# Moving the low-word subtractions of nine weight panels from GpSimd to VectorE in a two-block transformer kernel

## The chip, the cores and the metric

The kernel runs on all 8 cores of one Trainium2 chip. Each core makes 64 of the 512 tokens of the output and recomputes what it needs of earlier tokens, so the cores don't exchange data. The metric is the device time of the slowest core in microseconds. Comparisons leave disturbed runs out.

## The reference

Two transformer blocks stand one behind the other, in float32, with 1024 features and 512 tokens. What matters of the first, whose matrices the change touches:

```python
def first_block(x, norm1_g, w_in, q_norm_g, k_norm_g, rpb, w_pool, pool_scale, w_out, norm2_g, w_gate, w_up, w_down):
    h = rms_norm(x, norm1_g)
    proj = h @ w_in                                  # 1024 -> q 512, k 512, v 512, u 512
    q, k = rms_norm(q, q_norm_g), rms_norm(k, k_norm_g)      # per head of 64
    a = neighbourhood_attention(q, k, v, rpb)        # 8 heads, window of 8 rows x 16 columns
    p = multiscale_pool(u, w_pool, pool_scale)       # moving means over 2, 4, 8, 16 tokens, 4 groups
    x = x + concatenate([a, p]) @ w_out
    h2 = rms_norm(x, norm2_g)
    return x + (silu(h2 @ w_gate) * (h2 @ w_up)) @ w_down
```

The second block (sliding window attention beside a gated convolution, then a feed-forward part with a convolution) and the final norm follow on the same weight stream. The change doesn't touch them.

## The kernel before, in words

All weights come as one stream of panels of 16 blocks of 128 x 128 (128 partitions x 2048 columns, 1 MB each), loaded by SP's queue into a ring of slots. Panels 0 to 44 belong to the first block: 0 and 1 are the keys' weights, 2 and 3 the queries', 4 and 5 the values', 6 and 7 the pool's input `u`, 8 to 11 the output matrix `out1`, 12 to 33 `ffn1`, 34 to 44 `down1` (`SPLIT1` is 45).

In the first block each float32 product is made of three products of a shorter format. A panel is split in two tiles: `w_hi`, a rounded copy that ScalarE makes (L1168), and `w_lo`, the rest `panel - w_hi`. The split is done in two pieces, the first 9 blocks (1152 columns, `DVE_BLOCKS`) and the last 7 (896 columns, called the tail here). Three such pairs of tiles are in use in turn (`PARTS`). VectorE subtracts the first piece (`low_first`, L1490) and raises `lo_first`; the tail is subtracted either by GpSimd (`low_part` under `block.gpsimd`, L538) or by VectorE (`low_rest`), which raise `lo_rest`. Which engine does it is the list `BY_VECTOR`. TensorE waits for `lo_first` and `lo_rest` ahead of the blocks that it uses (`parts`), and SP waits for both before it loads another panel into the slot.

There is no scheduler: the order on each engine is that of the code, and the engines run in step by semaphores. In time:

1. Keys (panels 0, 1), then the queries' tiles, then the first five steps of the values. Meanwhile ScalarE and VectorE take the keys (`key_squares`, `sum_keys`, `scale_keys` at L1546), the queries (`take_queries`, L1554 and L1556) and norm the queries (`norm_queries`, L1485 and L1571). TensorE transposes the keys (`turn_keys`, L682) and ScalarE copies them (L1145). Panels 3 to 6 are split here. The first scores (L771) need the first query norm.
2. Sixteen units of attention (`for u in range(UNITS + LAG)`): TensorE makes scores (L771), VectorE adds the bias and finds the row's least negated score (`negated_scores`, L1612), ScalarE takes the exponential (L1292), VectorE divides by the sum (L1622), TensorE transposes (L780), ScalarE copies (L1300) and TensorE makes outputs of four units (L794). Beside them TensorE goes on with the values and with `u`. Panels 7 to 10 are split here, each piece in a unit that `SPLIT_AT` names: ScalarE's two pieces in two units, one behind the other, and VectorE's `low_part` one unit behind the first of them.
3. GpSimd makes the pool's moving sums from `u` (L555, L562, L565), TensorE multiplies them by the pool's weights (L831), and VectorE makes the low part of the result (L1516).
4. `out1`, with the residual on VectorE (L1665, L1667) and the parts of the next norm; panels 11 to 14 are split here. From here on, VectorE does both pieces of panel 12 and of all later ones. Then `ffn1`, `down1` and the second block, in which TensorE takes the weights as they are.

Of the kernel before, what the change touches and what calls it, by code (L numbers as in the profile page):

```python
# [57 lines left out]
PER_PANEL = 16  # L58
PANEL = PER_PANEL * P
SLOTS = 3  # L60
PARTS = 3
# [6 lines left out]
def offsets(parts):  # L68

    first, at = {}, 0  # L70
    for name, n in parts:
        first[name] = at
        at += n
    return first, at
# [6 lines left out]
FIRST, BLOCKS = offsets([("k", 4 * KC), ("q", 4 * KC), ("v", 4 * KC), ("u", 4 * KC), ("out1", KC * KC),  # L81
                         ("ffn1", 2 * FC * KC), ("down1", FC * KC), ("k2", KC), ("v2", KC),
                         ("quads", 32 * KC), ("mix", 8 * KC), ("out2", KC * KC),
                         ("ffn2", 2 * FC * KC), ("down2", FC * KC)])
# [49 lines left out]
SPLIT1 = FIRST["k2"] // PER_PANEL  # L134
# [74 lines left out]
RING = ring_places()  # L209


BY_VECTOR = [*range(FIRST["ffn1"] // PER_PANEL, SPLIT1)]


def pieces(name):
# [12 lines left out]
def two_blocks(nc):  # L228
# [188 lines left out]
    def of_panel(i):  # L417
        return slot(RING[i][0])

    def wait_panel(engine, i):  # L420
        s, _, uses = RING[i]
        engine.wait_ge(w_landed[s], 16 * (uses + 1))
# [8 lines left out]
    def bits(ap):  # L431

        return ap.bitcast(F32)
# [25 lines left out]
    with es, nc.Block() as block:  # L459
# [70 lines left out]
        @block.gpsimd  # L530
        def _(pool):
            for i, value in enumerate((EPS1, EPS2, HD * EPS1)):
                pool.memset(eps[:, i:i + 1], value).then_inc(eps_ready, 1)
            def low_part(i):

                pool.wait_ge(hi_done, 2 * i + 2)
                c = slice(DVE_BLOCKS * P, PANEL)
                pool.tensor_tensor(w_lo[:, i % PARTS, c], of_panel(i)[:, c], bits(w_hi[:, i % PARTS, c]),  # L538
                                   ALU.subtract).then_inc(lo_rest, 1)

            for i in range(PARTS):
                low_part(i)
            first_out = FIRST["out1"] // PER_PANEL
            for i in range(PARTS, first_out):
                low_part(i)

            pool.wait_ge(pool_landed, 32)
            steps = 0
            for t, g in enumerate(GROUPS):
                pool.wait_ge(taken, U_TILE[t] + 1)  # L550
                src, n = u_in[:, t, :], WPAD
                for i in range(g + 1):
                    n -= 1 << i
                    to = sums[:, i % 2, :]
                    pool.tensor_tensor(to[:, 0:n], src[:, 0:n], src[:, 1 << i:(1 << i) + n], ALU.add)\  # L555
                        .then_inc(pool_step, 1)
                    steps += 1
                    pool.wait_ge(pool_step, steps)
                    src = to
                first = PAD - (1 << g)  # L560
                mean = sums[:, (g + 1) % 2, 0:WIN]
                pool.tensor_tensor(mean, src[:, first:first + WIN], pool_d[:, g, :], ALU.mult).then_inc(pool_step, 1)  # L562
                steps += 1
                pool.wait_ge(pool_step, steps)
                pool.tensor_tensor(pool_d[:, g, :], mean, u_in[:, t, PAD:PAD + WIN], ALU.subtract)\  # L565
                    .then_inc(pool_in, 1)
                pool.wait_ge(pool_in, t + 1)
                if t == 0:
                    low_part(first_out)
            for i in range(first_out + 1, SPLIT1):  # L570
                if i not in BY_VECTOR:
                    low_part(i)

            pool.wait_ge(mm_done, TILE["down1"] + KC)
            for h in range(2):
                pool.tensor_tensor(both_halves[:, h * OWN:(h + 1) * OWN], ident[:, 0:OWN], ident[:, OWN:P], ALU.add)\
                    .then_inc(paired, 1)
# [565 lines left out]
        def _(act):  # L1143
# [67 lines left out]
            def token_root(name):  # L1211

                act.wait_ge(token_sums, TOKEN_STEP[name] + 1)
                cols = pieces(name)
                if all(rows == P for rows, _, _ in cols):
                    cols = [(P, None, slice(cols[0][2].start, cols[-1][2].stop))]
                for rows, _, c in cols:
                    ins = root(rs_col[0:rows, c], ps[0:rows, TURN_BANK, c], 0)
                ins.then_inc(token_rooted, 1)
# [228 lines left out]
        def _(dve):  # L1448
# [44 lines left out]
            def low_first(i):  # L1493
                dve.wait_ge(hi_done, 2 * i + 1)
                low_words(i, slice(0, DVE_BLOCKS * P) if i else FIRST_PARTS[1]).then_inc(lo_first, 1)

            def low_rest(i):

                if i - 1 not in BY_VECTOR:
                    dve.wait_ge(lo_rest, i)  # L1500
                dve.wait_ge(hi_done, 2 * i + 2)
                low_words(i, slice(DVE_BLOCKS * P, PANEL)).then_inc(lo_rest, 1)

            def low_part(i):
                low_first(i)
                if i in BY_VECTOR:
                    low_rest(i)
# [485 lines left out]
```

## Time and profile before

| what | value |
|---|---|
| timed runs | 476.98, 483.22, 483.61 us, median 483.22 |
| profiled execution | 476.59 us, span of its slowest core 474.8 us |
| spans of the eight cores | 470.1 to 474.8 us |
| busy on the slowest core | TensorE 93%, VectorE 57%, ScalarE 46%, GpSimd 9% of the span |

The profiled execution lies at the low end of the timed runs. The difference of 1.8 us between its time and the span is what lies around the span. A time line starts at the span's begin; an instruction's row gives its start, its length, its line in the code, what it writes and reads, and in brackets how long its engine had been idle and what ended that.

### The profile page before, as it was taken

Reading aid. Unit: us, or ns where it says so; the run is one execution under the profiler, and the core shown is the slowest. Engines: PE = TensorE matmul, PEld = TensorE weight load, DVE = VectorE, ACT = ScalarE, POOL = GpSimd, SP = SyncE. Lnnn points to the kernel's source line nnn. Section 1 sums busy time; section 2 is a strip of 40 time slices with the busy share of each in tenths; the row PEclk is TensorE's granted clock in tenths of the full one; section 3 lists DMA queues with packets and bytes.
Section 4 is the critical chain, followed back from the end, with each engine's and each line's share of the span. In section 5 each row is a group of like instructions: output and inputs, shape, how many; then the busy total and the mean of one; then the engine's idle time right before and its main releaser. Section 6 shows DMA issues by size and latency. Waiting matters only on the chain.

```text
span 474.8 us, 7243 instructions; the slowest of 8 cores (470.1 to 474.8 us)
## 1 busy us (share of the span) xinstructions
PE 441.9 (93%) x2826; PEld 315.2 (66%) x2826; DVE 268.7 (57%) x530; ACT 218.6 (46%) x425; POOL 42.2 (9%) x39
## 2 busy tenths in 40 slices
PE   1996989998958999999999999999999999999994
PEld 1886857777958999999999999823224333333531
DVE  1687877596593998888885665301353123333320
ACT  3689643576474867676663644301333023111210
POOL 0322420077400000000000000000000000000000
PEclk9997899998988999999999999999999999999998
DMA  7986240432799779766655375599999999999960
GB/s 188 354 268 218 100 167 0 123 113 89 233 315 336 268 262 319 262 237 213 246 197 211 138 271 215 197 337 337 344 342 351 341 346 322 324 344 346 335 232 22
DMA packets 18093, 117.11 MB, mean 247 GB/s; under 512 B 2439, under 2 KB 3017, under 8 KB 4681
## 3 DMA queue, kind: packets, MB, share of 16 engines
q1 hardware_dynamic: 18061, 116.66, 72.2%
q8 instruction: 22, 0.36, 0.3%
q14 instruction: 10, 0.08, 0.1%
HBM read 116.39 MB, written 0.26 MB: 246 GB/s over the span
## 4 chain that ended last, share of the span: by engine, by line
PE 79%; DVE 8%; ACT 6%; DMA 2%; issue 2%; SPq 1%; DVEq 0%; ACTq 0%
PE ps L613 25%; PE ps L900 17%; PE ps L614 11%; PE ps L904 9%; PE ps L694 4%; PE ps L1133 4%; DMA ring<-weights 2%; DVE w_lo L1490 2%; ACT w_hi L1168 2%; PE ps L908 2%; PE ps L794 1%; PE ps L771 1%; DVE sum_sq L1473 1%; SPq L492 1%; PE ps L780 1%
## 5 line engine op out<-in xcount | busy, mean ns | idle before, releaser
L613 PE MATMUL ps<-h1s,w_hi 128*128 128x388 f32 x352 | 106.3, 372 | 6.3 <-DVE x L1667 4.9
L614 PE MATMUL ps<-h1s,w_lo 128*128 128x194 f32 x352 | 90.6, 257 | 0.0
L613 PEld LDWEIGHTS ps<-h1s,w_hi 128*128 128x128 f32 x352 | 68.1, 193 | 6.7 <-DVE x L1667 5.1
L614 PEld LDWEIGHTS ps<-h1s,w_lo 128*128 128x128 f32 x352 | 69.0, 196 | 0.0
L1490 DVE TENSOR_TENSOR w_lo<-ring,w_hi 128x1152 fp32r<-128x1152 f32 (+2 forms) x38 | 48.7, 1292 | 5.6 <-ACT w_hi L1168 5.4
L1168 ACT ACTIVATE w_hi<-ring 128x896 fp32r<-128x896 f32 (+2 forms) x50 | 50.9, 1043 | 1.3 <-DMA ring<-weights 1.2
L613 PE MATMUL ps<-g,w_hi 128*128 128x388 f32 x176 | 50.9, 362 | 0.0
L1490 DVE TENSOR_TENSOR w_lo<-late_ring,w_hi 128x1152 fp32r<-128x1152 f32 (+1 forms) x40 | 48.1, 1220 | 1.7 <-ACT w_hi L1168 1.7
L614 PE MATMUL ps<-g,w_lo 128*128 128x194 f32 x176 | 44.3, 252 | 0.0
L1168 ACT ACTIVATE w_hi<-late_ring 128x1152 fp32r<-128x1152 f32 (+1 forms) x40 | 41.2, 1050 | 0.0
L538 POOL TENSOR_TENSOR w_lo<-ring,w_hi 128x896 fp32r<-128x896 f32 x12 | 28.1, 2345 | 82.0 <-ACT w_hi L1168 81.9
L614 PEld LDWEIGHTS ps<-g,w_lo 128*128 128x128 f32 x176 | 33.6, 191 | 0.0
L613 PEld LDWEIGHTS ps<-g,w_hi 128*128 128x128 f32 x176 | 33.1, 188 | 0.0
L667 PE MATMUL ps<-w_hi,hks 128*128 128x512 f32 x64 | 21.8, 418 | 10.0 <-DVE w_lo L1524 10.0
L1292 ACT ACTIVATE probs<-probs,neg_max 96x384 f32<-96x384 f32 (+2 forms) x24 | 13.5, 564 | 26.7 <-DVE neg_max L1612 26.7
L613 PE MATMUL ps<-hws,w_hi 128*128 128x388 f32 (+1 forms) x64 | 23.5, 420 | 0.0
L1249 ACT ACTIVATE low<-ps 128x194 f32<-128x194 f32 (+1 forms) x24 | 7.7, 328 | 33.8 <-PE ps L614 29.5
L694 PE MATMUL ps<-w_hi,hks 128*128 128x512 f32 x64 | 23.0, 413 | 0.0
L667 PEld LDWEIGHTS ps<-w_hi,hks 128*128 128x128 f32 x64 | 12.8, 200 | 13.1 <-DVE w_lo L1524 10.0
L1809 DVE COPY f_in<-ps 128x8 f32<-128x8 f32 (+1 forms) x12 | 1.4, 161 | 34.9 <-PE ps L908 34.9
L613 PE MATMUL ps<-mix,w_hi 128*128 128x388 f32 x64 | 19.7, 375 | 0.0
L1691 DVE TENSOR_TENSOR f_in<-ps,low 128x388 f32<-128x388 f32 x22 | 12.3, 561 | 12.0 <-PE ps L614 12.0
(244 smaller groups left out, 745.7 us busy)
## 6 DMA issues: line engine op xcount, KB each, us to landing
late_ring<-weights SPq DMA_DIRECT2D x40, 1024.0 KB, 10.9
ring<-weights SPq DMA_DIRECT2D x36, 1024.0 KB, 8.0
more_ring<-weights SPq DMA_DIRECT2D x23, 1024.0 KB, 22.9
last_slot<-weights SPq DMA_DIRECT2D x3, 1024.0 KB, 23.1
xk<-x_keys SPq DMA_DIRECT2D x3, 512.0 KB, 9.5
quad_tok<-quad_bias SPq DMA_DIRECT2D x1, 1536.0 KB, 11.2
bias<-rel_bias SPq DMA_DIRECT2D x1, 1470.0 KB
bias_late<-rel_bias SPq DMA_DIRECT2D x1, 882.0 KB
```

The source lines that it names most:

```text
L538: pool.tensor_tensor(w_lo[:, i % PARTS, c], of_panel(i)[:, c], bits(w_hi[:, i % PARTS, c]), ALU.subtract).then_inc(lo_rest, 1)
L613: pe.matmul(out[:, 0:2 * n], w_hi[:, slot, c], x, start=start, stop=False)
L614: return pe.matmul(out[:, 0:n], w_lo[:, slot, c], x[:, 0, :], start=False, stop=stop)
L667: ins = pe.matmul(bank(TILE["k"] + i), hks[:, k, e, t], w[:, slot, c], start=k == 0 and j == 0, stop=k == KC - 1 and j == 2)
L694: ins = pe.matmul(bank(n), hks[:, k, e, t], w[:, slot, c], start=k == 0 and j == 0, stop=k == KC - 1 and j == 2)
L900: return pe.matmul(ps[i * OWN:(i + 1) * OWN, b, 0:w.shape[-1]], x, w, start=start, stop=stop)
L904: return pe.matmul(ps[i * QUARTER:(i + 1) * QUARTER, b, 0:w.shape[-1]], x, w, start=start, stop=stop)
L1133: ins = pe.matmul(half_of_output(half), g2[:, f, :], weight(FIRST["down2"] + KC * f + 4 * half, 4), start=False, stop=f == FC - 1)
L1168: act.activation(w_hi[:, i % PARTS, c], of_panel(i)[:, c], ACT.Copy).then_inc(hi_done, 1)
L1292: act.activation(p, p, ACT.Exp, scale=-1.0, bias=neg_max[0:n, u % 4:u % 4 + 1], accum_out=exp_sum[0:n, u % 4:u % 4 + 1]).then_inc(done, 1)
L1490: return dve.tensor_tensor(w_lo[:, i % PARTS, c], of_panel(i)[:, c], bits(w_hi[:, i % PARTS, c]), ALU.subtract)
L1691: dve.tensor_tensor(x, banks(n, HIGH), low[:, HALVES[n] % 2, :, 0:WIN], ALU.add).then_inc(taken, 1)
```

## The change

The list `BY_VECTOR` begins with panel 3 (`PARTS`) in place of panel 12. GpSimd keeps the tails of panels 0 to 2 and the pool's sums; its calls for panels 3 to 11 are taken out. VectorE's `low_part` then calls `low_rest` right behind `low_first` for these nine panels. `low_rest` waits for ScalarE's second piece, and for panel 3, the first in the list, for GpSimd's tail of panel 2.

```diff
-BY_VECTOR = [*range(FIRST["ffn1"] // PER_PANEL, SPLIT1)]
+BY_VECTOR = [*range(PARTS, SPLIT1)]
...
             for i in range(PARTS):
                 low_part(i)
-            first_out = FIRST["out1"] // PER_PANEL
-            for i in range(PARTS, first_out):
-                low_part(i)
 
             pool.wait_ge(pool_landed, 32)
...
                 pool.wait_ge(pool_in, t + 1)
-                if t == 0:
-                    low_part(first_out)
-            for i in range(first_out + 1, SPLIT1):
-                if i not in BY_VECTOR:
-                    low_part(i)
```

With the eight lines fewer, L1490 of the kernel before is L1482 after, L1485 is L1477, L1516 is L1508, L1554 and L1556 are L1546 and L1548, L1571 is L1563.

On VectorE, before the first scores, from the key scalings to the first query norm. Before:

```order
L1546 TENSOR_TENSOR k_tok<-k_tok,k_factor 128x512 x4
L1490 TENSOR_TENSOR w_lo<-ring,w_hi 128x1152
L1554 TENSOR_TENSOR q_raw<-ps,low 128x194
...
L1490 TENSOR_TENSOR w_lo<-ring,w_hi 128x1152
L1485 RECIPROCAL sum_sq<-sum_sq 128x194
L1571 SCALAR_TENSOR_TENSOR q<-q_raw,vec,sum_sq 128x96
```

And in the changed kernel, the same place on VectorE:

```order
L1538 TENSOR_TENSOR k_tok<-k_tok,k_factor 128x512 x4
L1482 TENSOR_TENSOR w_lo<-ring,w_hi 128x1152
L1482 TENSOR_TENSOR w_lo<-ring,w_hi 128x896
L1546 TENSOR_TENSOR q_raw<-ps,low 128x194
...
L1482 TENSOR_TENSOR w_lo<-ring,w_hi 128x1152
L1482 TENSOR_TENSOR w_lo<-ring,w_hi 128x896
L1477 RECIPROCAL sum_sq<-sum_sq 128x194
L1563 SCALAR_TENSOR_TENSOR q<-q_raw,vec,sum_sq 128x96
```

The tail of panel 4 now stands ahead of the query tiles, and that of panel 6 ahead of the query norm.

On VectorE, behind the last unit of attention: the last `u` tile, panel 10 and the low parts of the pool's results. Before:

```order
L1554 TENSOR_TENSOR u_in<-ps,low 128x210
L1556 TENSOR_TENSOR u_in<-u_in,rs_w 128x210
...
L1490 TENSOR_TENSOR w_lo<-ring,w_hi 128x1152
L1516 SCALAR_TENSOR_TENSOR mix<-ps,vec,mix 128x194 x4
L1630 TENSOR_TENSOR mix<-ps,mix 128x3x32
```

And in the changed kernel:

```order
L1546 TENSOR_TENSOR u_in<-ps,low 128x210
L1548 TENSOR_TENSOR u_in<-u_in,rs_w 128x210
...
L1482 TENSOR_TENSOR w_lo<-ring,w_hi 128x1152
L1482 TENSOR_TENSOR w_lo<-ring,w_hi 128x896
L1508 SCALAR_TENSOR_TENSOR mix<-ps,vec,mix 128x194 x4
L1622 TENSOR_TENSOR mix<-ps,mix 128x3x32
```

The tail of panel 10 stands between its first piece and the pool's low parts.

## Rows read from the trace of the kernel before

**Rows 1.** The chain's shares of the span by engine (page).
```profile
PE 79%; DVE 8%; ACT 6%; DMA 2%; issue 2%; SPq 1%; DVEq 0%; ACTq 0%
```

**Rows 2.** Groups by shape: GpSimd; VectorE 0 to 60; VectorE 60 to 145 us.
```profile
L538 POOL TENSOR_TENSOR w_lo<-ring,w_hi 128x896 fp32r<-128x896 f32 x12 | 28.1, 2345 | 82.0 <-ACT w_hi L1168 81.9
...
L1490 DVE TENSOR_TENSOR w_lo<-ring,w_hi 128x1152 fp32r<-128x1152 f32 x6 | 8.1, 1356 | 3.5 <-ACT w_hi L1168 3.4
...
L1490 DVE TENSOR_TENSOR w_lo<-ring,w_hi 128x896 fp32r<-128x896 f32 x1 | 1.1, 1083 | 0.0
```

**Rows 3.** Chain that ended last, 55 to 61 us: start, length, what.
```profile
55.56 0.66 PE ps L682 x4
...
56.24 0.69 ACT k L1145 x2
...
58.01 1.06 ACT w_hi L1168
...
59.17 1.36 DVE w_lo L1490
```

**Rows 4.** Lines L1546, L1571: shortest, median, longest ns.
```profile
L1546 DVE TENSOR_TENSOR k_tok<-k_tok,k_factor x4: 685/689/2592, 46.0 to 47.8; 128x512 f32<-128x512 f32 x4
...
L1571 DVE SCALAR_TENSOR_TENSOR q<-q_raw,vec,sum_sq x6: 209/312/689, 61.9 to 68.7; 128x96 f32<-128x96 f32 x4, 128x2 f32<-128x2 f32 x2
```

**Rows 5.** Timeline of GpSimd: start, length, engine, line, operation.
```profile
47.58 2.30 POOL L538 TENSOR_TENSOR w_lo<-ring,w_hi 128x896 fp32r<-128x896 f32 x1 [5.21 <-ACT w_hi L1168]
...
94.30 2.13 POOL L538 TENSOR_TENSOR w_lo<-ring,w_hi 128x896 fp32r<-128x896 f32 x1 [31.82 <-ACT w_hi L1168]
...
115.53 1.59 POOL L565 TENSOR_TENSOR pool_d<-sums,u_in 128x194 f32<-128x194 f32 x1
```

**Rows 6.** Waits of VectorE: total us, times, longest.
```profile
DVE k_factor L1541 <- ACT sq L1228: 2.1, 4, 0.6
```

**Rows 7.** Timeline of VectorE.
```profile
53.59 0.36 DVE L1556 TENSOR_TENSOR q_raw<-q_raw,rs_w 128x194 f32<-128x194 f32 x1
...
55.65 1.86 DVE L1556 TENSOR_TENSOR q_raw<-q_raw,rs_w 128x194 f32<-128x194 f32 x1
...
94.52 0.56 DVE L1612 CUSTOM_DVE_ANT_0 probs<-ps,bias_late 98x384 f32<-98x384 f32 x1 [1.69 <-DMA bias_late<-rel_bias]
...
95.19 1.45 DVE L1622 TENSOR_SCALAR probs<-probs,inv_sum 96x384 f32<-96x384 f32 x1
...
97.23 0.42 DVE L1622 TENSOR_SCALAR probs<-probs,inv_sum 98x384 f32<-98x384 f32 x1
...
103.96 2.76 DVE L1490 TENSOR_TENSOR w_lo<-ring,w_hi 128x1152 fp32r<-128x1152 f32 x1
...
127.82 1.90 DVE L1667 TENSOR_TENSOR x<-x,low 128x194 f32<-128x194 f32 x1
```

**Rows 8.** Timeline of TensorE, four starts behind waits.
```profile
39.07 0.53 PE L708 MATMUL ps<-mats,v 128*128 128x1 f32 x4 [1.64 <-DVE v L1584]
...
63.06 0.89 PE L771 MATMUL ps<-k,q 64*96 64x384 f32 x4 [0.86 <-DVE q L1571]
...
108.38 2.12 PE L794 MATMUL ps<-pt,v 128*64 128x96 f32 x24 [2.30 <-ACT pt L1300]
...
117.22 0.57 PE L831 MATMUL ps<-pool_d,w_pool 128*128 128x194 f32 x2 [0.67 <-DVE mix L1516]
```

**Rows 9.** Windows: length, busy PE to POOL; PEclk; DMA share; GB/s.
```profile
40.70:50.70 10.00, 7.63 (x31) 7.28 (x29) 7.90 (x12) 6.80 (x14) 3.97 (x2) 0.50 0.29 110
...
64.00:105.00 41.00, 41.00 (x251) 31.29 (x252) 30.15 (x83) 20.39 (x53) 8.16 (x8) 1.00 0.30 94
...
154.00:334.00 180.00, 179.77 (x1230) 160.21 (x1234) 117.90 (x184) 95.38 (x160) 0.60 (x2) 1.00 0.70 248
```

**Rows 10.** Timeline of ScalarE, second pieces of panels 7 and 9.
```profile
93.28 0.95 ACT L1168 ACTIVATE w_hi<-ring 128x896 fp32r<-128x896 f32 x1
...
104.15 0.96 ACT L1168 ACTIVATE w_hi<-ring 128x896 fp32r<-128x896 f32 x1
```

## The prediction

> **What bounds the kernel now.** I read the page first, then the chain of waits, then timelines of the stretches that the change touches. 79% of the chain is TensorE's own work [rows 1], so the time is the sum of TensorE's work and of the places where it waits for another engine. From 64 to 105 us and again from 154 to 334 us it is busy without a gap [rows 9], and what is lost ahead of such a stretch is not won back in it. GpSimd is not the bound anywhere: its twelve tail subtractions take 28.1 us in all and it waited 82 us for ScalarE's high words ahead of them [rows 2]. So the change counts in the places where the chain leaves TensorE and runs through VectorE: 57 to 63 us, 98 to 108 us, 114 to 118 us, and 124 to 140 us, all before 154 us.
>
> **What the change moves.** Nine subtractions (the last 896 columns of panels 3 to 11) leave GpSimd, where one takes 2345 ns on average, and go to VectorE, where one such subtraction already stands in the stretch and takes 1083 ns [rows 2]. The bill on VectorE is 9 x 1.083 = 9.75 us. Nothing is made or dropped, no DMA is added. VectorE is in order, so each new subtraction holds back all that is queued behind it, and it also waits for ScalarE's second piece of the panel, which until now only GpSimd waited for.
>
> **What comes back.** Several of VectorE's instructions are long only while GpSimd subtracts. Of the four key scalings three take about 0.69 us and one 2.592 [rows 4], and this last one starts at 47.84 during GpSimd's subtraction of 47.58 to 49.88 [rows 5]: 1.90 us. The same reading gives 1.50 at 55.65 (1.86 for an instruction that takes 0.36 at 53.59), 0.38 at 61.91 (689 ns where the median is 312) [rows 4], 1.03 at 95.19 (1.45 for one that takes 0.42 at 97.23, while GpSimd subtracts from 94.30 on), 1.40 at 103.96 (2.76 for 1.356) and 1.54 at 127.82 (1.90 for an addition of 194 columns, 0.36) [rows 2, 4, 5, 7]. The sum is 7.75 us, 2.0 less than the bill. Which of the two counts is settled place by place. Had the long instructions another cause, nothing would come back: with panels 4 and 6 at 0.9 + 1.08, panels 7 to 9 at 0.8 + 2 x 1.08 + 0.7, panel 10 at 1.05 and panel 11 at 1.08, by the steps below, that is +7.8, the upper bound of the sum.
>
> The Trainium skill ("SBUF — State Buffer", section "SBUF: two separate sides") says that VectorE with two SBUF inputs and GpSimd share a port pair under an exclusive lock: who starts first keeps it for the whole instruction. By that rule all 7.75 us vanish with the nine subtractions. The lengths above agree with it.
>
> **Panel 3, at 39 us.** VectorE next takes the key sums, four times waiting for ScalarE, 2.1 us in all and 0.6 at the longest [rows 6]. The first three waits take up the 1.08. If that cover were gone it would cost 1.08. Taken: 0.
>
> **Panels 4 and 5, 50 to 57 us.** Panel 4's subtraction adds 1.08 ahead of the query tiles, and the key scalings ahead of it lose 1.90, so the query tiles come some 0.8 earlier. This doesn't show: the chain runs through TensorE's transposes at 55.56, then ScalarE at 56.24 [rows 3]. Panel 5's 1.08 falls where VectorE loses 1.50 of stall and waits for ScalarE anyway. Taken: 0 for both. Without the 1.90, panel 4 would delay ScalarE by nearly 1.
>
> **Panel 6, at 59 us.** The chain is ScalarE's high words at 58.01, VectorE's low words at 59.17 to 60.53, then the reciprocal and the query norm, then the first scores of TensorE at 63.06 [rows 3, 8]. The tail now stands between: +1.08. GpSimd's subtraction there goes, and with it the 0.38. Sum: +0.70, all on the path, since TensorE has no gap after 64 us.
>
> **Panels 7 to 9, 92 to 108 us.** Panel 7's tail waits for ScalarE's second piece (93.28 + 0.95 = 94.23) [rows 10] and ends at 95.3; the next score row had started at 94.52 after a wait for the late bias [rows 7], so +0.8, and the 1.03 comes back just behind it. Panels 8 and 9 add 1.08 each and 1.40 comes back. On VectorE alone this is 0.8 - 1.03 + 1.08 + 1.08 - 1.40 = +0.5. But ScalarE's exponentials start later with the later score rows, and with them its second pieces of panels 8 and 9 (the one of panel 9 stood at 104.15 with 0.96) [rows 10]; VectorE must now wait for both, which I put at 0.4 and 0.3 by following both engines in order. Sum +1.2, between +0.5 (no such wait) and +1.7 (one of GpSimd's sums of 0.5 gets in between). It reaches TensorE through the last score rows, the exponentials and the copies, for which TensorE idles 2.30 before 108.38 [rows 8].
>
> **Panel 10, at 115 us.** VectorE subtracts the low words and then makes the low part of the pool's first product, on which TensorE waits 0.67 before 117.22 [rows 8]. Its last pool product at 117.22 and the outputs behind it wait for this and for GpSimd's last difference, which took 1.59 at 115.53 [rows 5] because VectorE was subtracting. Both now stand behind one more tail: +1.05. If GpSimd gets in between the two pieces it is 0.5 more, on VectorE's side. Behind it TensorE has its work ready, so this counts in full.
>
> **Panel 11, at 126 us.** The tail adds 1.08 and the residual at 127.82 loses 1.54: -0.45, on the chain.
>
> **Queues.** SP starts the load of a slot's next panel when both pieces of the old panel are subtracted. The tails of panels 8 to 10 follow their first pieces at once, where GpSimd was still busy with the pool at 115.53 [rows 5], so no load starts late; that of panel 7 starts later by 1.0 (the tail of panel 4 ends at some 50.9 in place of 49.88), and panel 7 is not split before 91. Taken: 0. GpSimd's own sums of the pool lose a subtraction ahead of them and gain VectorE's as neighbours.
>
> **Sum.** 0.70 + 1.2 + 1.05 - 0.45 = +2.5 us, on the profiled execution 476.6 + 2.5 = 479.1. The three timed runs are 476.98, 483.22 and 483.61, so the profiled one lies at the low end of them. On the median 483.2 the forecast is 485.7, 0.5% up. From no change, 2% (9.7 us) is about what a measurement of this kernel can tell.
>
> **Rivals.**
> *The returned waits win.* The tails fall into waits of VectorE (it waits for ScalarE or the bias at most of these places) and only what is returned on the chain counts: -0.38 - 1.40 - 1.54 = -3.3, hence 473.3 on the profiled execution and 479.9 on the median. For it speaks that 7.75 of the 9.75 come back; against it that at 59.17 and 117.22 VectorE's own instructions are what the chain waits for [rows 3, 8]. By the rule of the Trainium skill on the port pair ("SBUF — State Buffer"), above, nothing more than these waits can come back. Chance 0.12.
> *More contention.* The tails make VectorE's subtractions stand in pairs next to GpSimd's sums, and each pair costs one more sum of 0.5 in three places, while nothing returns at 103.96 because the sums move under that subtraction: 2.5 + 1.5 + 1.4 = +5.4, 482.0 and 488.6. Chance 0.14.
> *The clock, slower.* TensorE waited 1.64 us before 39.07 [rows 8], and from 40.7 to 50.7 it was granted 0.50 of its speed, 1.2 GHz [rows 9]. The wait before 63.06 grows from 0.86 to some 1.6 by my sum. If that drops the clock again, ten such microseconds fall into the gapless stretch behind 64 us, where half the speed costs some 5 us; a second fall of the same length behind the wait at 108 costs up to 5 more there. With both, 2.5 + 5 + 5 = +12.5, 489.1 and 495.7; it is over 2% as soon as the two together pass 7.2. Against it: behind the wait of 0.86 the clock stayed at 1.00 [rows 8, 9], and behind the wait of 2.30 before 108.38 a fall would be no news, as that wait stands before the change too. Chance of this 0.08.
> That the change doesn't do what it says can be left out: the order on VectorE has the nine subtractions and GpSimd's lacks them.
>
> **How the numbers follow.** The forecast, from +1 (panels 7 to 9 at their low end, and panel 10 with a third of its cover) to +4 (their high end and one more sum), has 0.66. The range goes from below the low runs with the first rival's gain partly counted (476) to the median with the second rival's price (490.5); outside are the slower case and half of the first rival's. Faster by over 2% would need -9.7, more than all waits that come back on VectorE: 0.02. Slower by over 2% is the clock case: 0.08. Within 2%: 0.90.
>
> **What the profile after would show.** Nine more subtractions of 1.08 on VectorE and none of its other instructions at two or three times their length, but for some beside the pool's sums; the first scores about 0.7 later, the outputs before 110 about 1.9 later in all, the last pool product about 3 later, TensorE's gapless stretch from 156 to 157. I would be wrong if the key scaling stays long (then panel 4 costs 1), if the first scores come no later, or if the granted clock falls between 64 and 105 us.

## The result, and the profile after

The changed kernel took 479.50 us (median of 20 runs), the kernel before 480.89 in the 20 runs beside them. The ratio of the comparable runs is **1.0053, interval 1.0028 to 1.0078**, or +2.5 us (+1.3 to +3.7). Run again in another job, the same kernel gave 1.0014 (0.9999 to 1.0028), or +0.7 us. Three of the sixteen runs behind the first ratio (483.54, 483.72 and 483.74 us), like the first profile and the runs that the ratios leave out, have cores at a granted clock of 0.93 or less over the whole span; without these three the first difference is +1.6 us (478.70 on average against 477.08 in the ten runs before that lie below 480).

The forecast was +2.5 and a time within 2% of no change. The time is within 2%, and the change is slower, as forecast; that the first ratio reads +2.5 too is chance, as the terms of the sum below show.

The rows are those of the second job (profiled execution 477.52 us, slowest core 7 with a span of 475.7). Core 7 differs from core 3 in one point that matters below, so both are shown. The chain by engine on core 7, against [rows 1]:

```profile
PE 77%; DVE 8%; ACT 7%; DMA 3%; issue 3%; SPq 1%; DVEq 0%; ACTq 0%
```

Groups on core 3 (GpSimd; VectorE from 0 to 60 us, then from 60 to 145 us), against [rows 2]:

```profile
L538 POOL TENSOR_TENSOR w_lo<-ring,w_hi 128x896 fp32r<-128x896 f32 x3 | 7.0, 2337 | 26.0 <-ACT w_hi L1160 26.0
...
L1482 DVE TENSOR_TENSOR w_lo<-ring,w_hi 128x896 fp32r<-128x896 f32 x4 | 4.3, 1084 | 0.0
...
L1482 DVE TENSOR_TENSOR w_lo<-ring,w_hi 128x896 fp32r<-128x896 f32 x7 | 8.3, 1191 | 1.8 <-ACT w_hi L1160 1.8
```

GpSimd is left with three of twelve subtractions, and VectorE has them at 1084 ns where GpSimd had nothing to do, and at 1191 on average from 60 us on, where two of them stand beside the pool's sums. The four key scalings and the query norms, shortest, median and longest ns on core 3, against [rows 4]:

```profile
L1538 DVE TENSOR_TENSOR k_tok<-k_tok,k_factor x4: 683/684/691, 45.9 to 47.7; 128x512 f32<-128x512 f32 x4
...
L1563 DVE SCALAR_TENSOR_TENSOR q<-q_raw,vec,sum_sq x6: 214/314/319, 61.8 to 68.2; 128x96 f32<-128x96 f32 x4, 128x2 f32<-128x2 f32 x2
```

The 2592 and the 689 ns are gone. To see what that is worth, the span of each core is cut at the same events: the first key scaling, the first scores, the third and the fourth outputs of attention (`ps<-pt,v`), the first `ffn1` product, the first addition of `ffn1`. The start differs from core to core by 2 to 5 us in one execution; the stages behind it are alike within 0.1 us on most cores. The last stage but one is 12.0 to 13.6 us in all kernels but the first experiment, where two cores had 10.6, and from there to the end every core has 321.2 to 321.4. Lengths in us, read from the timelines of all eight cores of one execution each:

| kernel | to first scores | to third outputs | to fourth outputs | to first `ffn1` product |
|---|---|---|---|---|
| before | 17.03 (17.09, 17.16 on two cores) | 45.30 | 7.97 on three cores, 8.98 to 9.40 on five | 22.36 |
| after | 16.69 on four cores, 17.47 to 17.98 on four | 46.52 | 8.70 on five cores, 9.78 to 10.10 on three | 21.82 |

The chain of waits shows the first column, on core 3 and then on core 7 (start, length, what), against [rows 3]:

```profile
53.78 0.70 PE ps L686 x3
...
54.49 0.67 PE ps L674 x4
55.19 0.69 ACT k L1137 x2
...
58.12 2.36 DVE w_lo L1482 x2
60.48 1.29 DVE sum_sq L1477
...
61.79 0.69 DVE q L1563 x3
...
62.57 0.89 PE ps L763 x4
```

```profile
54.55 0.70 PE ps L686 x3
55.25 0.45 PE ps L674 x4
...
58.65 2.36 DVE w_lo L1482 x2
61.01 1.29 DVE sum_sq L1477
62.30 0.02 issue
62.32 0.69 DVE q L1563 x3
...
63.11 0.89 PE ps L763 x4
```

On both the low words now take 2.36 where [rows 3] have 1.36. What differs is when TensorE gets to the last key transposes: on core 3 at 54.49, 8.61 behind the first key scaling (45.88); on core 7 the timeline has them 9.96 behind its own (45.13). Over the 8 us from the first key scaling, TensorE is busy throughout and only its clock differs (columns as in [rows 9]; core 3, then core 7):

```profile
45.88:53.88 8.00, 8.00 (x46) 7.77 (x46) 7.79 (x13) 4.62 (x10) 0.00 (x0) 0.79 0.27 91
```

```profile
45.13:53.13 8.00, 8.00 (x37) 7.96 (x37) 7.79 (x13) 4.52 (x9) 0.00 (x0) 0.62 0.22 67
```

In slices of 1 us the clock is 0.50 for some 3 us on core 3 and for 6 us on core 7. Below, a fall of some 3 us is called short and one of 6 us or more long (on the other two cores with late scores, 2 and 4, it began 6 us ahead of the first key scaling and lasted some 10). Before the change a core with the same 0.79 was no faster than 9.51 to the same transposes, since there they waited for ScalarE's key copies, which stand behind VectorE's query tiles. This is TensorE of core 3 before:

```profile
53.56 1.23 PE L682 MATMUL ps<-mats,k_tok 128*128 128x128 f32 x8 [0.91 <-ACT k L1145]
```

The stage with panels 7 to 9 and the pool's, on TensorE of core 3 after, against [rows 8]:

```profile
96.53 1.41 PE L786 MATMUL ps<-pt,v 128*64 128x96 f32 x24 [0.40 <-ACT pt L1292]
...
102.53 0.45 PE L772 MATMUL ps<-mats,probs 98*128 98x98 f32 x3 [0.51 <-ACT pt L1292]
...
109.10 1.41 PE L786 MATMUL ps<-pt,v 128*64 128x96 f32 x24 [2.40 <-ACT pt L1292]
...
116.58 0.57 PE L823 MATMUL ps<-pool_d,w_pool 128*128 128x194 f32 x2 [0.67 <-issue]
117.81 1.44 PE L786 MATMUL ps<-pt,v 128*64 128x96 f32 x24 [0.66 <-DVE mix L1508]
```

The waits of 0.40, 0.51 and 2.40 stand where [rows 8] have 2.30 alone. TensorE's gapless stretch of [rows 9] has gaps now: 40.09 us busy from 64 to 105, where it was 41.00. VectorE and GpSimd on the same core (timeline), against [rows 5, 7]:

```profile
93.77 1.09 DVE L1482 TENSOR_TENSOR w_lo<-ring,w_hi 128x896 fp32r<-128x896 f32 x1 [1.43 <-ACT w_hi L1160]
...
99.78 1.09 DVE L1482 TENSOR_TENSOR w_lo<-ring,w_hi 128x896 fp32r<-128x896 f32 x1 [0.32 <-ACT w_hi L1160]
...
104.64 2.79 DVE L1482 TENSOR_TENSOR w_lo<-ring,w_hi 128x1152 fp32r<-128x1152 f32 x2
...
114.52 2.90 DVE L1482 TENSOR_TENSOR w_lo<-ring,w_hi 128x1152 fp32r<-128x1152 f32 x2 [0.48 <-ACT w_hi L1160]
...
117.35 1.39 DVE L1508 SCALAR_TENSOR_TENSOR mix<-ps,vec,mix 128x194 fp32r<-128x194 f32 x4
...
128.92 0.36 DVE L1659 TENSOR_TENSOR x<-x,low 128x194 f32<-128x194 f32 x1
```

```profile
98.32 3.62 POOL L552 TENSOR_TENSOR sums<-sums 128x207 f32<-128x207 f32 x3
...
104.96 2.86 POOL L552 TENSOR_TENSOR sums<-sums 128x207 f32<-128x207 f32 x2
...
114.88 1.59 POOL L562 TENSOR_TENSOR pool_d<-sums,u_in 128x194 f32<-128x194 f32 x1
```

Both pieces of a panel would take 1.36 + 1.08 = 2.44; at 104.64 and 114.52 they took 0.35 and 0.46 more, as one of GpSimd's operations got in. GpSimd's sums are longer: 2.86 and 3.62 for two and three that take some 0.53 each alone, where the kernel before has 1.13 and 2.82 for the same two and three (core 1).

### The profile page after: what moved, and what is told of

Its sections match the earlier page's. It is cut to its first block, busy times and chain, and to the rows that moved or that the text cites. A ratio compares the mean times of both kernels' runs of the same rounds, so it can differ in the third digit from the quotient of the medians.

```text
span 484.7 us, 7243 instructions; the slowest of 8 cores (473.5 to 484.7 us)
## 1 busy us (share of the span) xinstructions
PE 456.4 (94%) x2826; PEld 328.4 (68%) x2826; DVE 270.9 (56%) x539; ACT 218.9 (45%) x425; POOL 22.4 (5%) x30
## 4 chain that ended last, share of the span: by engine, by line
PE 79%; DVE 8%; ACT 6%; DMA 3%; issue 3%; SPq 1%; DVEq 0%; ACTq 0%
PE ps L605 25%; PE ps L892 16%; PE ps L606 11%; PE ps L896 8%; PE ps L686 5%; PE ps L1125 4%; DMA ring<-weights 3%; ACT w_hi L1160 2%; DVE w_lo L1482 2%; PE ps L900 2%; PE ps L786 1%; PE ps L763 1%; DVE sum_sq L1465 1%; SPq L489 1%; PE ps L772 1%
## 5 line engine op out<-in xcount | busy, mean ns | idle before, releaser
L605 PE MATMUL ps<-h1s,w_hi 128*128 128x388 f32 x352 | 108.3, 378 | 3.7 <-DVE x L1659 2.4
L605 PEld LDWEIGHTS ps<-h1s,w_hi 128*128 128x128 f32 x352 | 69.8, 198 | 4.1 <-DVE x L1659 2.7
L606 PEld LDWEIGHTS ps<-h1s,w_lo 128*128 128x128 f32 x352 | 70.9, 202 | 0.0
L1482 DVE TENSOR_TENSOR w_lo<-ring,w_hi 128x1152 fp32r<-128x1152 f32 (+2 forms) x47 | 57.4, 1243 | 12.4 <-ACT w_hi L1160 12.3
L1482 DVE TENSOR_TENSOR w_lo<-late_ring,w_hi 128x1152 fp32r<-128x1152 f32 (+1 forms) x40 | 48.1, 1218 | 1.7 <-ACT w_hi L1160 1.7
L659 PE MATMUL ps<-w_hi,hks 128*128 128x512 f32 x64 | 23.8, 452 | 9.6 <-DVE w_lo L1516 9.6
L686 PE MATMUL ps<-w_hi,hks 128*128 128x512 f32 x64 | 25.4, 453 | 0.0
L605 PE MATMUL ps<-hws,w_hi 128*128 128x388 f32 (+1 forms) x64 | 25.1, 444 | 0.0
L659 PEld LDWEIGHTS ps<-w_hi,hks 128*128 128x128 f32 x64 | 14.6, 228 | 12.9 <-DVE w_lo L1516 9.6
L605 PE MATMUL ps<-mix,w_hi 128*128 128x388 f32 x64 | 22.1, 412 | 0.0
L1239 ACT ACTIVATE low<-ps 128x388 f32<-128x388 f32 x22 | 10.8, 493 | 19.6 <-PE ps L606 19.6
## 6 DMA issues: line engine op xcount, KB each, us to landing
quad_tok<-quad_bias SPq DMA_DIRECT2D x1, 1536.0 KB, 10.6
```

Of the source, the lines that this page charges most:

```text
L605: pe.matmul(out[:, 0:2 * n], w_hi[:, slot, c], x, start=start, stop=False)
L606: return pe.matmul(out[:, 0:n], w_lo[:, slot, c], x[:, 0, :], start=False, stop=stop)
L659: ins = pe.matmul(bank(TILE["k"] + i), hks[:, k, e, t], w[:, slot, c], start=k == 0 and j == 0, stop=k == KC - 1 and j == 2)
L686: ins = pe.matmul(bank(n), hks[:, k, e, t], w[:, slot, c], start=k == 0 and j == 0, stop=k == KC - 1 and j == 2)
L1239: act.activation(low[:, t % 2, :, 0:w], banks(n, LOW), ACT.Copy).then_inc(low_ready, 1)
L1482: return dve.tensor_tensor(w_lo[:, i % PARTS, c], of_panel(i)[:, c], bits(w_hi[:, i % PARTS, c]), ALU.subtract)
```

## The experiments

The theory: VectorE and GpSimd exclude each other for these operations, so a moved tail returns its wait, and what the move costs is only where VectorE's tail stands ahead of something that TensorE waits for. The main rival: the moved subtractions cost their 1.08 each and nothing is returned. Each kernel is compared with the kernel before on the same chip in the same job.

**GpSimd subtracts almost nothing.** From the fourth panel on it makes 2 of the tail's 896 columns and leaves out 894.

```diff
-                c = slice(DVE_BLOCKS * P, PANEL)
+                c = slice(DVE_BLOCKS * P, PANEL if i < PARTS else DVE_BLOCKS * P + 2)
```

> GpSimd subtracts only 2 columns of the tails of panels 3 to 11 and leaves out the other 894; VectorE is as in the kernel before. Theory A (VectorE's long instructions are waits for GpSimd's subtractions): the key scaling of 2.59 takes 0.69, the query tile at 1.86 takes 0.36, the residual at 1.90 takes 0.36. From the first key scaling to the first scores (17.03 before) 1.3 to 1.5 less, from there to the third outputs (45.30) 0.5 to 1.4 less, to the fourth outputs unchanged, from there to the first ffn1 product (22.36) 1.5 less; in all 3.3 to 4.4 less. Theory B (they are long for another cause): no length changes, 0. Theory C (the time of this kernel moves by the granted clock alone): no stage is shorter at the same clock.

Ratio 0.9886 (0.9848 to 0.9924). In us of the stages: first scores after 14.87 to 15.66 on four cores and 16.58 to 16.97 on four, then 43.66 (six cores), 7.97 (all eight) and 20.83. GpSimd's groups and VectorE's key scalings:

```profile
L538 POOL TENSOR_TENSOR w_lo<-ring,w_hi 128x896 fp32r<-128x896 f32 x3 | 7.0, 2340 | 26.9 <-ACT w_hi L1168 26.9
L538 POOL TENSOR_TENSOR w_lo<-ring,w_hi 128x2 fp32r<-128x2 f32 x9 | 3.8, 431 | 66.8 <-ACT w_hi L1168 66.7
...
L1546 DVE TENSOR_TENSOR k_tok<-k_tok,k_factor x4: 683/685/692, 46.7 to 48.5; 128x512 f32<-128x512 f32 x4
```

So GpSimd's long subtractions hold back 1.4 us or more ahead of the scores on cores with a short fall of the clock, 1.64 in the units and 1.53 in `out1`; the prediction had put 0.38, 1.40 and 1.54 of the returned waits on the chain there. The 1.64 is more than the 0.5 to 1.4 expected of this run, and the longer fourth outputs of five cores before (8.98 to 9.40) are gone with it.

**One group of panels after the other.** The list alone decides; the other edits, not all of them shown, keep GpSimd's calls and the order of the counts in step.

```diff
-BY_VECTOR = [*range(FIRST["ffn1"] // PER_PANEL, SPLIT1)]
+BY_VECTOR = [3, 4, 5, *range(FIRST["ffn1"] // PER_PANEL, SPLIT1)]
...
+                if i - 1 in BY_VECTOR:
+                    pool.wait_ge(lo_rest, i)
...
-                low_part(i)
+                if i not in BY_VECTOR:
+                    low_part(i)
```

Panels 3 to 5:

> Only panels 3, 4 and 5 go to VectorE. Theory A, by the prediction's steps: 0. Theory A as the changed kernel's trace reads: the returned 1.90 is on the chain, so from the first key scaling to the first scores 1.0 to 1.1 less than 17.03, all else unchanged. Theory B: about 1 more, panel 4's tail on the chain.

With panel 6 too:

> Panels 3 to 6 go to VectorE. Theory A as the changed kernel's trace reads: from the first key scaling to the first scores 16.68, 0.35 less than before and 0.7 more than with panels 3 to 5 alone (bill 1.08, return 0.38); by the prediction's steps 17.7. All later stages unchanged. Theory B: 19.

With 7, 8 and 9 too:

> Panels 3 to 9 go to VectorE. Theory A: from the first scores to the third outputs 46.5 (45.30 before), and the stages behind it as before: 7.97 without a fall of the clock, then 22.36. Theory B: 47.3 or more in the first of these, nothing returned. Theory C: differences only in the stages with a fall of the clock.

Panel 11 alone:

> Only panel 11's tail goes to VectorE. Theory A: from the fourth outputs to the first ffn1 product 21.82 (22.36 before), every stage ahead as before; ratio 0.999. A theory that the return doesn't count there expects 23.4.

| kernel | ratio (interval) | to first scores, short fall (others) | third | fourth, short | `ffn1` |
|---|---|---|---|---|---|
| 3 to 5 | 0.9993 (0.9975, 1.0012) | 16.12 (16.72, 17.34) | 45.3 | 7.97 | 22.36 |
| 3 to 6 | 1.0022 (0.9996, 1.0048) | 16.68 (17.75, 17.96) | 45.36 | 7.97 | 22.36 |
| 3 to 9 | 1.0039 (1.0020, 1.0057) | 16.68 (17.38 to 17.76) | 46.53 | 7.96 | 22.36 |
| 11 | 0.9989 (0.9972, 1.0006) | 17.03 (17.21) | 45.30 | 7.97 | 21.83 |

The steps come apart and add up: -0.91 for panels 3 to 5 on cores with a short fall, +0.56 for panel 6, +1.17 for 7 to 9, nothing on the pool's stage until panel 10 is moved too (8.70 in the changed kernel, so +0.73), and -0.53 for panel 11. The rival falls with panels 3 to 5 and with panel 11, where a moved tail shortens its stage. In whole times one step is at the edge of what the runs tell (panels 3 to 5 alone can't be told from no change); the stages are what tells them.

**The changed kernel again**, on the chip of the next two kernels:

> The changed kernel once more, for a profile of all cores at a full clock. From the first key scaling to the first scores 16.68 on cores where TensorE's query tiles ran at full clock and some 17.7 where they ran at half; then 46.5; then 8.71 without a fall of the clock; then 21.82.

Its stages and rows are those of the section above.

**The tails on VectorE, but later.** The changed kernel with the second piece of four panels behind what TensorE waits for.

```diff
+LATE = {6, 8, 9, 10}
...
-                if i in BY_VECTOR:
+                if i in BY_VECTOR and i not in LATE:
                     low_rest(i)
...
+                if u == 1:
+                    low_rest(6)
+                if u == UNITS:
+                    low_rest(8)
+                    low_rest(9)
...
             attention_low(3)
+            low_rest(10)
```

> All nine tails on VectorE as in the change, but four of them later in VectorE's order, where it waits: panel 6's behind the second query norm, those of 8 and 9 behind the last division of the sixteen units, panel 10's behind the last attention outputs. Theory A: from the first key scaling to the first scores 15.7 to 16.9 (16.7 to 17.8 in the change), to the third outputs 43.9 to 44.6 (46.5), to the fourth outputs 7.97 to 8.2 without a fall of the clock (8.71), to the first ffn1 product 21.82 as in the change; 2.5 to 3 less than before, 4 to 5 less than the change, ratio to before 0.994. A theory that VectorE's added busy time as such costs (2.0 net) expects the change's time.

Ratio 0.9959 (0.9944 to 0.9975). First scores after 15.87 (16.58 to 17.13 on five cores), third outputs 43.75, `ffn1` 21.83 (one core 23.38: core 6 was granted 0.66 from 115 to 120 us, behind a wait of 1.69 before its last pool product, where core 0 had 1.00 behind a wait of 1.68). But the fourth outputs took 9.75, where 7.97 to 8.2 was expected.

**Also panel 10's first piece later.** ScalarE's two pieces and VectorE's first piece follow it behind the pool.

```diff
-SPLIT_AT = {at + piece: (_i, piece) for at, _i in zip((8, 10, 12, 17), _panels)
+SPLIT_AT = {at + piece: (_i, piece) for at, _i in zip((8, 10, 12), _panels)
...
             attention_high(3)
+            high_part(10, 0)
+            high_part(10, 1)
...
             attention_low(3)
+            low_first(10)
             low_rest(10)
```

> As late, and all of panel 10's split, ScalarE's two pieces too, stands behind the last attention outputs, where both engines wait for TensorE. Theory A: from the third to the fourth outputs 7.0 to 7.3 in place of 7.97, the rest as in late; ratio to before 0.992. If the panel's split comes too late there, TensorE waits for it in out1 and the next stage is longer than 21.82.

Ratio 0.9943 (0.9921 to 0.9965); on most cores 15.88, 43.74 and 21.82, but 8.74 to the fourth outputs where 7.0 to 7.3 was expected. The same miss of 1.5. VectorE, GpSimd and TensorE of core 0 there:

```profile
105.83 2.08 DVE L1485 TENSOR_TENSOR w_lo<-ring,w_hi 128x896 fp32r<-128x896 f32 x2
...
105.77 2.53 POOL L553 TENSOR_TENSOR sums<-sums 128x207 f32<-128x207 f32 x1
...
111.66 0.57 PE L824 MATMUL ps<-pool_d,w_pool 128*128 128x194 f32 x2 [0.69 <-DVE mix L1511]
```

One of GpSimd's sums took 2.53, some 2.0 too long, just while VectorE made the tails of 8 and 9 back to back. The last difference of the pool ended at 111.56, and TensorE's last pool product started at 111.66. (The row names VectorE, but in the code this product waits for `pool_in`, which GpSimd raises with that difference, and for a tile that VectorE had taken well before.) Either this (A) or VectorE's own delay of its last `u` tile (B) made the stage long. Two kernels part them: panel 9's tail behind the pool's low parts, where GpSimd is done, and the same tail ahead of them, where VectorE waited for ScalarE but GpSimd still summed.

```diff
                 if u == UNITS:
                     low_rest(8)
-                    low_rest(9)
...
+            low_rest(9)
             attention_low(3)
```

> As the second moved version (late10), but panel 9's tail is taken from behind the last division and stands behind the low parts of the pool's results, ahead of the last outputs' low part; panel 8's tail stays behind the last division. What is tested is why the stage from the third to the fourth outputs took 8.74 us there where 7.0 to 7.3 was expected. Theory A (the two tails of 8 and 9 keep GpSimd out of the pool's sums: one sum took 2.53 us at 105.77 under the pair, and the last pool product waits for GpSimd): with one tail of 1.08 ahead that sum takes some 1.45, the stage 7.66, and the out1 stage stays within 0.2 of 21.82, since VectorE waits 0.99 for ScalarE where the tail now stands. Scores 15.9 and third outputs 43.7 as before. Ratio to the kernel before about 0.992. Theory B (the two tails only delay VectorE's own last u tile, 107.83): the u tile comes 0.9 earlier and the stage is 7.8, the same on this kernel; the companion run with the tail in VectorE's wait ahead of the pool's low parts tells the two apart.

> As late_9p, but panel 9's tail stands right ahead of the low parts of the pool's results, where VectorE waited 0.65, 1.01 and 0.83 us for ScalarE in the late10 run while GpSimd was still making the last sums (it ended at 111.56). Theory A (the lock on GpSimd counts): one of GpSimd's last operations is held 0.5 to 1.1 longer, the stage from the third to the fourth outputs is 8.2 to 8.8. Theory B (VectorE's own time counts): the tail falls into VectorE's waits and the stage is as in late_9p, about 7.7 to 7.9. Out1 stage 21.82 by both.

The fourth outputs came after **7.67** (7.66 to 7.69 on all cores) in the first and **8.51** (8.50 to 8.52) in the second. GpSimd of the first, then VectorE and GpSimd of the second (core 0):

```profile
107.79 1.53 POOL L553 TENSOR_TENSOR sums<-sums 128x207 f32<-128x207 f32 x1
...
110.70 0.54 POOL L553 TENSOR_TENSOR sums<-u_in 128x209 f32<-128x209 f32 x1
```

```profile
109.12 1.08 DVE L1485 TENSOR_TENSOR w_lo<-ring,w_hi 128x896 fp32r<-128x896 f32 x1
...
109.22 1.38 POOL L553 TENSOR_TENSOR sums<-u_in 128x209 f32<-128x209 f32 x1
```

The sum that took 0.54 in the first took 1.38 in the second, under the tail at 109.12: 0.84 of wait, and the stage is 0.84 longer, though VectorE had time to spare. That is A. The other stages are the same in both on most cores (15.88, 43.74, 21.83). Ratios 0.9892 (0.9843 to 0.9940) and 0.9907 (0.9873 to 0.9941), which the whole times alone would not part; the first is the best of all kernels that do the whole work, with the stages at -1.15, -1.56, -0.30 and -0.53 against before, or -3.5 us on a core with a short fall of the clock.

## Why the prediction held, and where its steps did not

Term by term, forecast against the stages on cores with a short fall:

| step | forecast | measured |
|---|---|---|
| panel 3 | 0 | 0 |
| panels 4 and 5 | 0 | -0.91 (up to +0.4 with a long fall) |
| panel 6 | +0.70 | +0.56 |
| panels 7 to 9 | +1.2 | +1.22 |
| panel 10 | +1.05 | +0.73 |
| panel 11 | -0.45 | -0.54 |
| sum | +2.5 | +1.06 |

**Panel 3.** Right: from VectorE's low words of this panel to the first key scaling it is 6.94 to 6.99 us in the changed kernel and 6.96 to 6.98 before, so the waits for ScalarE took up the 1.08.

**Panels 4 and 5: this step failed.** The prediction said that the 0.8 gained by the query tiles "doesn't show", because the chain runs through TensorE's transposes. That was read from one core, the slowest, on which a fall of the clock had made TensorE itself just as late (0.50 from 40.7 to 50.7, [rows 9]). On core 3 the transposes waited 0.91 for ScalarE's copies behind VectorE (four more cores had them 9.51 to 9.52 behind the first scaling as well, with TensorE idle ahead of them), and this wait came back. Where the fall lasted 6 us the gain is lost and more: before, cores with such a fall lost hardly anything, since their transposes would have waited anyway (17.09 and 17.16 on cores 0 and 6); after, nothing covers the slow products. Four of eight cores were longer than before (17.47 to 17.98 against 17.03), and the slowest core sets the time. So with a long fall the sum is +1.06 + (17.98 - 16.69) = +2.35, without it +1.06. The measured +1.6 lies between these, and the interval of the +0.7 (0.0 to +1.3) holds the lower one; the mean over all eight cores' spans grew by 0.96 us in that job. How often a long fall met the slowest core in the timed runs isn't shown. That the total of +2.5 was met is therefore chance: this step was off by 0.9 on one kind of core and by 0.4 the other way on the other.

**Panel 6.** The place and the sign were right. On the chain the low words grow by 1.00, the norm gives back 0.37 (0.38 by [rows 4]) and the reciprocal 0.07: +0.56.

**Panels 7 to 9.** Right in size, in part by luck. The mechanism came: ScalarE's exponentials and second pieces slide behind later score rows, and TensorE waits for its copies. Of the two waits of VectorE for ScalarE that the prediction put at 0.4 and 0.3, the one for panel 8 is 0.32, and the one for panel 9 isn't there. TensorE waits at two more places than forecast, 0.40 before 96.53 and 0.51 before 102.53, and hardly longer before the outputs (2.40 for 2.30). Of the 1.40 returned at 103.96 only 1.05 came, since a sum got in; this 0.35 stands in place of the missing 0.3.

**Panel 10: the wait was misread.** The prediction had the last pool product and the outputs behind it wait for VectorE's first low part and for GpSimd's last difference, had both come one tail later, and counted 1.05 in full. These are TensorE, GpSimd and VectorE before, on core 4, whose clock there is 1.00:

```profile
115.80 0.57 PE L831 MATMUL ps<-pool_d,w_pool 128*128 128x194 f32 x2 [0.67 <-DVE mix L1516]
```

```profile
114.11 1.59 POOL L565 TENSOR_TENSOR pool_d<-sums,u_in 128x194 f32<-128x194 f32 x1
```

```profile
115.28 1.07 DVE L1516 SCALAR_TENSOR_TENSOR mix<-ps,vec,mix 128x194 fp32r<-128x194 f32 x3
```

GpSimd's difference ended at 115.70, 0.10 ahead of the product. After the change it ended at 116.47, 0.11 ahead of the product at 116.58, and VectorE's first low part came later than that, at 117.35. So the product waits for GpSimd and not for VectorE, and counted from the third outputs it starts after 7.47 or 7.48 us in both kernels: the tail didn't delay it. What waits for VectorE is the fourth outputs, whose bank the first low part sets free. That part starts 1.30 later, after 8.25 in place of 6.95 from the third outputs, as GpSimd did get in between the two pieces (2.90, where the one piece before took 1.50). But before the change it had ended 0.60 ahead of the outputs at 116.30, and most of this covers the rest: TensorE has a new wait of 0.66 before 117.81, and the stage is 0.73 longer. "This counts in full" missed this cover.

**Panel 11.** Right: the residual's 1.90 is 0.36.

**The rivals.** That the returned waits win is true of the waits and not of this kernel: they are worth 3.2 us in the units and `out1` by the first experiment and 1.4 or more ahead of the scores, but the tails stand where they cost more than that. Against this rival the prediction held that VectorE is what the chain waits for at 117.22, and there it was GpSimd. "More contention" is there in one form, on GpSimd's own sums (2.86, 3.62), where it cost TensorE nothing in this kernel (the last difference ends 7.37 us behind the third outputs, before as after); in the two later-tail versions the same cost was on the path. The clock did not fall from 64 to 105 us (1.00 on all cores). It does fall behind TensorE's long wait at 109, before as after: 105 to 112 us on core 7 after is at 0.80, on core 3 at 1.00, and the stage is 10.10 against 8.70. By the Trainium skill ("SBUF — State Buffer", section "SBUF: two separate sides") the engine that starts first holds the port pair for a whole instruction. The two runs with panel 9's tail agree on the whole instruction, with 0.84 of wait for GpSimd and 0.84 of stage. Who starts first can't be read from the recorded starts: the sum at 105.77 starts 0.06 ahead of VectorE's subtraction at 105.83 and yet waits for it.

**What the profile would show.** The instructions at two or three times their length are gone except beside the sums, as forecast. The first scores were 0.35 earlier or up to 0.95 later instead of 0.7 later; "the first scores come no later" was one of the prediction's own signs of being wrong, and it came on four of eight cores. The outputs before 110 are 0.9 to 2.2 later than before, counted from the first key scaling, for 1.9. The last pool product is later by the same 0.9 to 2.2, for 3. A shift of the gapless stretch to 156 or 157 can't be told, as the start of a core varies by more than the change.

**What stays open:** why the fall of the clock behind the key scalings lasts 3 us on one core, 6 on another and 10 on a third in the same execution. What would hold it short wasn't tried.

## What to carry to other kernels

A wait that vanishes on one engine is worth what the chain of the core shows, so look at the chain of several cores before writing "doesn't show"; the slowest core may owe its place to something else. When two engines exclude each other, price a moved instruction for both: ahead of which consumer does it stand on its new engine, and which instruction of the other engine does it lock out at that moment. A subtraction that nobody needs soon belongs behind the last instruction that somebody waits for, on both engines; here that turned ratios of 1.0053 and 1.0014 into 0.9892, each against the kernel before in its own job.

## What the runs showed of the hardware

The exclusion goes both ways with the whole length: VectorE's key scaling took 2592 ns beside GpSimd's subtraction and 691 without; GpSimd's sum took 2.53 us under two subtractions of VectorE and 1.53 under one. Between two subtractions that stood back to back GpSimd got in at 114.52 in the changed kernel (2.90 for 2.44), but not at 105.83 in the second later-tail version (2.08 for two, 2.53 for the sum). I can't say from these runs what decides it.

TensorE waits 2.2 to 2.4 us before its third outputs in both kernels, and behind this wait the stage is longer by 1.0 to 1.4 us, at a lower clock (0.76 to 0.84 from 105 to 112 us, 1.00 on the other cores), on five of eight cores before and three after. In the four versions with later tails that wait was 0.34 to 0.36, and the stage was the same on all eight cores within 0.05.
